# Memory attention on 64-row halves: normalised weights, and a result that comes out turned

### What does this kernel compute?

```python
MEM_HEADS = 4; MEM_HEAD_DIM = 64; MEM_LEN = 256

def _memory_attention(q, k, v):
    scores = jnp.einsum("bshd,bmhd->bhsm", q, k) * (MEM_HEAD_DIM ** -0.5)
    p = jax.nn.softmax(scores, axis=-1)
    out = jnp.einsum("bhsm,bmhd->bshd", p, v)
    return out.reshape(bsz, seq, MEM_WIDTH)
...
merged = (gate_r * (ret @ w_branch_ret[l]) + gate_s * (ssm @ w_branch_s5[l])
          + gate_m * (mattn @ w_branch_mem[l]))
h = h + merged @ w_out[l]
```

### Which lines change?

The masked copies of the queries give way to one plain copy, and each score matmul contracts over its own 64 rows; all four are issued together, the first head of each pair into one bank and the second into the other. A new step `anorm` takes the reciprocal of the sums on VectorE, behind `score`, and scales the exponentials on ScalarE ahead of their transposes. `amix` swaps its operands, so that its result comes out turned, each head in its own 64 rows of the bank; VectorE splits it at once, and the step `mturn` is gone.

```diff
# PE_STEPS
-... ("mix",), ("amix",), ("gate", 4), ("mturn",), ("rturn",), ("y",)
+... ("mix",), ("amix",), ("gate", 4), ("rturn",), ("y",)
# DVE_STEPS
-("ascore", 0), ("ascore", 1), ("score",), *low("g", 1, 4), *low(("gate", 4), 0, 4), ("g", 7), ("mix",), ("amix",), ("retained",), *low(("gate", 5), 0, 3), ("mturn",), ("rturn",),
+("ascore", 0), ("ascore", 1), ("score",), ("anorm",), *low("g", 1, 4), *low(("gate", 4), 0, 4), ("g", 7), ("mix",), ("amix",), ("retained",), *low(("gate", 5), 0, 3), ("rturn",),
# ACT_STEPS
-("ascore", 0), ("ascore", 1), ("aturn", 0), ("aturn", 1)
+("ascore", 0), ("ascore", 1), ("anorm", 0), ("anorm", 1), ("aturn", 0), ("aturn", 1)
...
# ScalarE
             elif k == "ascore":
-                mp = s[1]
-                act.wait_ge(max_ready, mp + 1)
-                for h2 in range(2):
-                    hd = 2 * mp + h2
-                    i = act.activation(psc[:, hd, :], bank(s)[:, MEM * h2:MEM * (h2 + 1)], ACT.Exp, ...)
+                act.wait_ge(max_ready, s[1] + 1)
+                for mp in range(2):
+                    hd = 2 * mp + s[1]
+                    i = act.activation(psc[:, hd, :], bank(s)[:, MEM * mp:MEM * (mp + 1)], ACT.Exp, ...)
                 i.then_inc(misc_out["act"], 1)
+            elif k == "anorm":
+                act.wait_ge(pinv_ready, 1)
+                for hd in range(2 * s[1], 2 * s[1] + 2):
+                    i = act.activation(psc[:, hd, :], psc[:, hd, :], ACT.Copy, scale=pinv[:, hd:hd + 1])
+                i.then_inc(anorm_done, 1)
# TensorE
             elif k == "ascore":
-                ps = free(s)
+                if s[1]:
+                    continue
+                both = [free(("ascore", h2)) for h2 in range(2)]
                 read_out(pe, ("uturn",))
                 read_out(pe, ("mk",))
-                for h2 in range(2):
-                    mm = pe.matmul(ps[:, MEM * h2:MEM * (h2 + 1)], qmz[:, 2 * s[1] + h2, :], km[:, s[1], :], start=True, stop=True)
-                mm.then_inc(misc_full, 1)
+                for mp in range(2):
+                    for h2 in range(2):
+                        rows = slice(MD * h2, MD * (h2 + 1))
+                        mm = pe.matmul(both[h2][:, MEM * mp:MEM * (mp + 1)], memory_q[rows, mp, :], km[rows, mp, :], start=True, stop=True)
+                        if mp:
+                            mm.then_inc(misc_full, 1)
             elif k == "aturn":
-                read_out(pe, ("ascore", s[1]))
+                pe.wait_ge(anorm_done, s[1] + 1)
...
             elif k == "amix":
-                for hd in range(MH):
+                for mp in range(2):
                     for mt in range(2):
-                        mm = pe.matmul(ps[:, MD * hd:MD * (hd + 1)], p_t[:, 2 * hd + mt, :], vm[:, mt, MD * hd:MD * (hd + 1)],
-                                       start=mt == 0, stop=mt == 1)
+                        for h2 in range(2):
+                            hd = 2 * mp + h2
+                            mm = pe.matmul(ps[MD * h2:MD * (h2 + 1), P * mp:P * (mp + 1)], vm[:, mt, MD * hd:MD * (hd + 1)], p_t[:, 2 * hd + mt, :],
+                                           start=mt == 0, stop=mt == 1, skip_group_check=True)
                 mm.then_inc(misc_full, 1)
-            elif k == "mturn":
-                pe.wait_ge(mo_done, 1)
-                turn(s, [tile(mo, i) for i in range(2)])
# VectorE
             elif k == "uturn":
...
-                for mp in range(2):
-                    i = tt(qmz[:, 2 * mp:2 * mp + 2, :], bank(s)[:, (2 + mp) * P:(3 + mp) * P].unsqueeze(1).to_broadcast([P, 2, P]),
-                           col("pair").unsqueeze(2).to_broadcast([P, 2, P]), ALU.mult)
+                i = dve.tensor_copy(memory_q[:, :, :], bank(s)[:, SW:2 * SW].rearrange("p (a t) -> p a t", a=2))
             elif k == "ascore":
                 by_pe(dve, s)
-                part = slice(2 * mp, 2 * mp + 2)
+                part = slice(s[1], MH, 2)
...
+            elif k == "anorm":
+                read_out(dve, ("ascore", 1))
+                dve.reciprocal(pinv, psum_).then_inc(pinv_ready, 1)
             elif k == "amix":
-                by_pe(dve, s)
-                read_out(dve, ("ascore", 1))
-                dve.wait_ge(x_ready, 2)
-                link(dve.reciprocal(pinv, psum_))
-                tt(mo[:, :].rearrange("p (h d) -> p h d", h=MH), bank(s)[:, 0:SW].rearrange("p (h d) -> p h d", h=MH),
-                   pinv.unsqueeze(2).to_broadcast([P, MH, MD]), ALU.mult).then_inc(misc_out["dve"], 1)
-                read_out(dve, s)
-                dve.sem_inc(mo_done, 1)
-            elif k == "mturn":
                 by_pe(dve, s)
                 src = bank(s)[:, 0:SW].rearrange("p (a t) -> p a t", a=2)
                 out_done(s, pair_out(mo_hl[:, :, 0, :], mo_hl[:, :, 1, :], src))
```

More of the change, by code:

```diff
@@ L145 @@
     ("q", 7), ("bu", 1), ("state", 5), ("state", 6), ("qkturn", 1), ("v", 7), ("qkturn", 0), ("ascore", 0), ("ascore", 1), ("score",),
-    ("g", 7), ("aturn", 0), ("aturn", 1), ("mix",), ("amix",), ("gate", 4), ("mturn",), ("rturn",), ("y",), ("gate", 5), ("yturn",),
+    ("g", 7), ("aturn", 0), ("aturn", 1), ("mix",), ("amix",), ("gate", 4), ("rturn",), ("y",), ("gate", 5), ("yturn",),
     ("br", 0, 2), ("glu",), ("br", 0, 1), ("br", 1, 2), ("br", 1, 1), ("br", 0, 0), ("br", 1, 0), ("gturn", 0), ("gturn", 1), ("out_half", 0),
@@ L160 @@
     *low(("gate", 3), 3, 4), *low("q", 0, 1), ("gm", 4), ("gm", 5), ("gm", 6), ("gm", 7), ("carry",), *low("q", 1, 3), ("scan", 0),
-    *low("q", 3, 4), *low("g", 0, 1), ("q", 7), ("scan", 1), ("ascore", 0), ("ascore", 1), ("score",), *low("g", 1, 4),
-    *low(("gate", 4), 0, 4), ("g", 7), ("mix",), ("amix",), ("retained",), *low(("gate", 5), 0, 3), ("mturn",), ("rturn",),
+    *low("q", 3, 4), *low("g", 0, 1), ("q", 7), ("scan", 1), ("ascore", 0), ("ascore", 1), ("score",), ("anorm",), *low("g", 1, 4),
+    *low(("gate", 4), 0, 4), ("g", 7), ("mix",), ("amix",), ("retained",), *low(("gate", 5), 0, 3), ("rturn",),
     *low(("gate", 5), 3, 4), ("y",), *low(("br", 0), 0, 4), *low(("br", 1), 0, 4), ("glu",), ("br", 0, 2), ("br", 0, 1),
@@ L174 @@
     ("u", 7), ("gate", 0), ("gate", 1), ("gate", 2), ("gate", 3), ("state", 6), ("qkturn", 1), ("v", 7), ("qkturn", 0), ("ascore", 0), ("ascore", 1),
-    ("aturn", 0), ("aturn", 1), ("g", 7), ("gate", 4), ("y",), ("gate", 5), ("yturn",), ("glu",), ("gturn", 0), ("gturn", 1),
+    ("anorm", 0), ("anorm", 1), ("aturn", 0), ("aturn", 1), ("g", 7), ("gate", 4), ("y",), ("gate", 5), ("yturn",), ("glu",), ("gturn", 0), ("gturn", 1),
     ("hnorm",), ("wq", 0), ("score2", 0), ("wq", 1), ("score2", 1), ("wq", 2), ("score2", 2), ("wq", 3), ("score2", 3), ("sel", 0), ("xe",),
@@ L209 @@
 MISC_READER = {"bturn": "dve", "lturn": "act", "memrow": "dve", "uturn": "dve", "gm": "dve", "qkturn": "act",
-               "score": "dve", "mix": "dve", "rturn": "dve", "ascore": "act", "aturn": "act", "amix": "dve", "mturn": "dve",
+               "score": "dve", "mix": "dve", "rturn": "dve", "ascore": "act", "aturn": "act", "amix": "dve",
                "y": "dve", "yturn": "act", "glu": "dve", "gturn": "dve", "hturn": "dve", "score2": "act"}
@@ L369, in build_program @@
     um = at("nh", 4096, "um", [P, 2, 4, P])
-    qmz = at("cs", 0, "qmz", [P, 4, P])
+    memory_q = at("cs", 0, "memory_q", [P, 2, P])
     d_row = at("xf", 2048, "d_row", [P, SW])
@@ L386, in build_program @@
     ssm_hl = at("m", 11264, "ssm_hl", [P, 2, 2, P], BF16)
-    mo = at("m", 12288, "mo", [P, SW])
-    mo_hl = at("m", 13312, "mo_hl", [P, 2, 2, P], BF16)
+    mo_hl = at("cs", 1024, "mo_hl", [P, 2, 2, P], BF16)
     ws = at("lam", 0, "ws", [P, 2, 2, HALF])
@@ L464, in build_program @@
         sem(n) for n in ("tanh_g", "gg_done", "ret_sq", "ret_rs", "ret_done", "rethl_ready"))
-    max_ready, mo_done, mohl_ready, merged_done = sem("max_ready"), sem("mo_done"), sem("mohl_ready"), [sem(f"merged_done{i}") for i in range(2)]
+    max_ready, pinv_ready, anorm_done, mohl_ready, merged_done = sem("max_ready"), sem("pinv_ready"), sem("anorm_done"), sem("mohl_ready"), [sem(f"merged_done{i}") for i in range(2)]
     mer_done, hsq_done, hrs_done = sem("mer_done"), sem("hsq_done"), sem("hrs_done")
@@ L837, in _ @@
             elif k == "ascore":
-                mp = s[1]
-                act.wait_ge(max_ready, mp + 1)
-                for h2 in range(2):
-                    hd = 2 * mp + h2
-                    i = act.activation(psc[:, hd, :], bank(s)[:, MEM * h2:MEM * (h2 + 1)], ACT.Exp, bias=nb[:, hd:hd + 1],
-                                       scale=MD ** -0.5, accum_out=psum_[:, hd:hd + 1])
-                i.then_inc(misc_out["act"], 1)
+                act.wait_ge(max_ready, s[1] + 1)
+                for mp in range(2):
+                    hd = 2 * mp + s[1]
+                    i = act.activation(psc[:, hd, :], bank(s)[:, MEM * mp:MEM * (mp + 1)], ACT.Exp, bias=nb[:, hd:hd + 1],
+                                       scale=MD ** -0.5,
```

(4 more changed lines are left out.)

### What does the profiler show before the change?

The page is one execution under the profiler, slowest core; times in us unless marked ns, Lnnn a source line. Parts: engine busy times, 40 slices in busy tenths (PEclk is TensorE's granted clock), DMA queues, the critical chain, the costliest instruction groups (busy, mean ns, idle before and its releaser), DMA issues.

```text
span 667.5 us, 6443 instructions; the slowest of 8 cores (661.7 to 667.5 us)
## 1 busy us (share of the span) xinstructions
PE 529.0 (79%) x2018; PEld 272.0 (41%) x2018; DVE 461.6 (69%) x1175; ACT 161.1 (24%) x368; POOL 189.9 (28%) x186
## 2 busy tenths in 40 slices
PE   3999998999989898895957757657757758657765
PEld 1474585554555458842423323223223323223322
DVE  4959989779799966359585485485486385486335
ACT  4775732000122002232121021021021021021112
POOL 0027100000592003232532333333433433323400
PEclk9999999999989899897997787797877787887898
DMA  7996383348967675999999999999999999999993
GB/s 225 317 309 204 131 288 134 126 137 283 319 208 254 212 268 168 311 342 335 344 345 326 341 337 338 347 339 332 337 342 341 345 327 341 336 340 346 332 344 150
DMA packets 34738, 191.90 MB, mean 287 GB/s; under 512 B 3984, under 2 KB 4240, under 8 KB 17424
## 3 DMA queue, kind: packets, MB, share of 16 engines
q0 software_dynamic: 18432, 134.23, 58.9%
q1 hardware_dynamic: 15696, 56.52, 25.5%
q10 hardware_dynamic: 576, 0.74, 0.5%
HBM read 190.95 MB, written 0.52 MB: 287 GB/s over the span
## 4 chain that ended last, share of the span: by engine, by line
PE 35%; DVE 25%; DMA 23%; issue 12%; ACT 3%; POOL 1%; SPq 0%; POOLq 0%; DVEq 0%; ACTq 0%
DMA rows<-in_experts,idx 21%; PE main L949 10%; PE main L907 6%; PE main L908 6%; PE main L909 6%; PE main L1132 5%; DVE wf L1225 4%; DVE junk L1592 3%; DMA x_turned<-in_x_turned 1%; DVE match L1578 1%; DVE match L1579 1%; DVE chosen L1580 1%; POOL rows L698 1%; PE misc L1140 1%; DVE apart L1225 1%
## 5 line engine op out<-in xcount | busy, mean ns | idle before, releaser
L949 PE MATMUL main<-rows,diag 128*128 128x512 f32 x508 | 263.4, 681 | 107.6 <-ACT diag L725 107.5
L1592 DVE CUSTOM_DVE_ANT_0 junk<-rows,x_expert 128x1024 f32<-128x1024 f32 x128 | 153.9, 1224 | 122.1 <-DMA rows<-in_experts,idx 121.8
L949 PEld LDWEIGHTS main<-rows,diag 128*128 128x128 f32 x508 | 109.1, 220 | 261.9 <-issue 132.0
L698 POOL DMA_INDIRECT rows<-in_experts,idx x128 | 138.6, 1083 | 248.0 <-PE main L949 193.4
L907 PE MATMUL main<-w,x_turned 128*128 128x512 bf16 (+1 forms) x192 | 68.3, 356 | 13.5 <-DVE w L1221 10.2
L908 PE MATMUL main<-w,x_turned 128*128 128x512 bf16 (+1 forms) x192 | 68.3, 356 | 0.0
L909 PE MATMUL main<-w,x_turned 128*128 128x512 bf16 (+1 forms) x192 | 68.1, 355 | 0.0
L881 ACT ACTIVATE gel<-hid 128x4 f32<-128x4 f32 (+2 forms) x37 | 7.6, 205 | 244.8 <-DVE hid L1592 244.8
L1225 DVE TENSOR_TENSOR wf<-wf 128x1024 bf16<-128x1024 f32 x44 | 58.0, 1408 | 0.4
L725 ACT ACTIVATE diag<-con,fac 128x128 f32<-128x128 f32 x127 | 41.0, 390 | 8.2 <-DVE fac L1184 8.2
L637 POOL TENSOR_SCALAR stat<-stat 128x1 f32<-128x1 f32 (+2 forms) x11 | 8.0, 725 | 99.2 <-ACT x_rows L744 51.1
(11 more groups left out here) (340 smaller groups left out, 632.3 us busy)
## 6 DMA issues: line engine op xcount, KB each, us to landing
wf<-in_weights SPq DMA_DIRECT2D x44, 512.0 KB, 7.5
wf<-in_weights SPq DMA_DIRECT2D x4, 2048.0 KB, 9.9
stage<-in_weights SPq DMA_DIRECT2D x20, 256.0 KB, 9.6
x_turned<-in_x_turned SPq DMA_DIRECT2D x8, 512.0 KB, 8.0
x_rows<-in_x_rows SPq DMA_DIRECT2D x8, 512.0 KB, 10.5
more_stage<-in_weights SPq DMA_DIRECT2D x12, 256.0 KB, 10.1
apart<-in_weights SPq DMA_DIRECT2D x4, 512.0 KB, 6.0
rows<-in_experts,idx POOLq DMA_INDIRECT x128, 22.0
```

Source lines behind the costliest of these rows:

```text
L698: pool.indirect_dma_start(buf[n % NBUF][:, :], None, ins["experts"], bass.IndirectOffsetOnAxis(idx[:, n:n + 1], 0)).then_inc(got[n % NBUF] ...
L949: mm = pe.matmul(sum_ps[j][:, :], diag[:, n % 8, :], buf[n % NBUF][:, D + j * HALF:D + (j + 1) * HALF], start=False, stop=n == LAST - 1)
L1592: dve.tensor_tensor_reduce(junk[:, n % 2, :], buf[n % NBUF][:, 0:D], xe[:, :], 1.0, 0.0, ALU.mult, ALU.add, hid[:, n:n + 1]).then_inc(dott ...
```

### What were the times without the change?

| | before |
|---|---|
| median of 3 runs | 669.1 us (668.05 to 669.26) |
| the profiled execution | 669.31 us, span of its slowest core 667.5 us (cores 661.7 to 667.5) |
| TensorE matmul busy in the span | 529.0 us (79%) |
| VectorE busy in the span | 461.6 us (69%) |
| ScalarE busy in the span | 161.1 us (24%) |
| 190 to 200 us: TensorE, VectorE, ScalarE busy | 10.00, 9.86, 1.66 us |
| 216 to 226 us: TensorE, VectorE, ScalarE busy | 10.00, 9.79, 0.38 us |

### Faster or slower?

Change in run time: -0.4%.

The changed kernel takes 666.56 us (median of 6 runs, against 668.89 us for the kernel before in the same comparison): ratio 0.996, interval 0.9945 to 0.9975, so it is faster by about 0.4%, outside the range given. One disturbed run of the six, 697.37 us, is in the median and not in the ratio.

What follows compares the result with a forecast made beforehand. The prediction took VectorE, working almost without a break between 177 and 231 us, to set the time. Its terms, +0.8 - 0.98, gave about -0.2 us, passed on to the end: 668.9 us, range 667.1 to 670.2.

Steps and rivals of the forecast that it cites:

- the offset that did not come: On VectorE behind the score: a new wait and the reciprocal were to add 0.8 us, set against 0.98 us saved.
- What bounds the stage: Between 177 and 231 us: VectorE's order sets the time; TensorE work saved ahead only lengthens its 2.58 us wait.
- The split, 0.98 us: VectorE's split of the turned result, moved into a 0.81 us wait for GpSimd's factors: the whole 0.98 us saved.
- The reciprocal, plus 0.8 us: VectorE, ahead of the weights' low parts: about 0.55 us new wait and 0.25 us reciprocal with hand-over, 0.8 us later.
- Passed on to the end unchanged: From the stage to the kernel's end: the sum, about -0.2 us, was to reach the end as it stood.
- The way it was said to become slower: At the scores: heads don't overlap, TensorE's clock stays low, late projection outweighs the split: 670.8 us; slower given 0.14.

### Why was the prediction too high: the offset that did not come, and what was not passed on unchanged?

The main cause of the measured gain (666.56 against 668.89 us, ratio 0.996) is that VectorE splits the turned result of the memory attention into its high and low parts while it would wait for the factors from GpSimd that scale the retention, and no longer later, just ahead of the high part of the turned retention, where VectorE has no idle time. With this split alone put back, and all else of the change kept, the kernel took 668.61 us, no faster than the kernel before (668.67 us, ratio 0.9999). With the turned result alone in the kernel before, nothing normalised, it took 666.93 us (668.75 us before; ratio 0.9982, interval 0.9963 to 1.0001, so by itself not quite clear of the noise).

- **What bounds the stage.** The prediction said that VectorE's order sets the time and that TensorE's saved work is worth nothing. For TensorE's saved work the runs agree: with the score matmuls back on 128 rows, 0.76 us more of TensorE, the changed kernel took 666.61 us; and with the split put back late but all of TensorE's shorter work kept, nothing was gained (668.61 us). That VectorE's order always sets the time is less true. TensorE did take the lead on four of the eight cores of the changed kernel, where its granted clock fell (0.74 to 0.86 in the mean from 1 us after VectorE's first maximum over the scores to `g`, 1.00 on the other four): there `g`, the projection that VectorE multiplies into the retention, was taken up 13.2 to 14.4 us after that maximum, and 12.4 to 12.5 us on the other four (core 2: granted clock 0.70 from 185.0 to 196.4 us, where it was 1.00 before).
- **The split, 0.98 us.** It said that the split moves into a wait of 0.81 us for GpSimd and so comes off whole. That was right: the stretch it left, from the scaling of the retention to the high part of the turned retention, went from 5.4 to 4.3 us in the mean of the cores. The term was a little small: from the start of the split at 207.37 to the next instruction at 208.47 the rows of the kernel before have 1.10 us. In the changed kernel the split, 0.88 us from its start at 198.74 to 199.62, fits because the reciprocal and the multiplication, 0.63 us, left the same place; 0.56 us of waiting remain.
- **The reciprocal, plus 0.8 us.** The prediction added this for the reciprocal and its wait, now ahead of the seven low parts of the weights. This is the first step that failed, and the larger one. VectorE did wait 0.50 us for the last exponentials and started its seven low parts 0.67 us later. But the prediction took their length as fixed, and it was not: it fell from 10.4 to 8.8 us. Before, they started while a GpSimd product was under way, and the first two took 1.83 and 2.42 us where the others took 1.4; after, they started 0.10 us ahead of GpSimd's next instruction and held it off for 9.77 us. The row for it was in the profile of the kernel before: one GpSimd product of 8.58 us beside others of 1.26 us. The retention was scaled 0.4 us sooner in the mean, not 0.8 us later.
- **This is no gain of its own.** With GpSimd held back in the kernel before, the seven also took 8.8 us, and the kernel 669.72 us (ratio 1.0009, interval 0.9996 to 1.0022): GpSimd gave its factors so late that what VectorE had gained went into waiting for them. With the split put back late in the changed kernel, the seven took 8.8 us on seven of eight cores and the retention was scaled 0.5 us sooner than before, and the kernel was no faster (668.61 us). With the early reciprocal alone in the kernel before, the seven took 9.8 us and the kernel 669.85 us (1.001, interval 0.9996 to 1.0025); without the reciprocal in the changed kernel it took 666.67 us. So the true price of the reciprocal and its wait is about nothing, as far as these times can tell.
- **Passed on to the end unchanged.** The prediction passed the stage's saving on to the end as it stood. This is the second step that failed. TensorE waits for VectorE ahead of the transposes of the merged result; the prediction counted this idle time only as room for TensorE's own saved work. What VectorE saves shortens it, from 2.94 to 1.07 us on core 0. Behind it that core's granted clock was 0.61 in 5 us before and 1.00 after, and the stretch from the low part of the first half of merged to the second half of h took 13.4 and 12.1 us. In the mean over the cores it was 13.3 and 12.6 us; with the turned result alone 12.3, with the split put back 13.4. That the lower clock costs this time is read from these rows: core 0's first four transposes of merged took 1.11 us before, at a granted clock of 0.50, and 0.66 us after, at 1.00, and in the 5 us TensorE started 15 matmuls at 0.61 and 21 at 1.00. That the shorter idle time keeps the clock up is the author's estimate and not shown: core 0 agrees, 0.61 behind the longer idle time and 1.00 behind the shorter, but core 2 of the changed kernel had 0.75 in the 5 us behind an idle time of 0.92 us.
- **The sum with what was measured**, from the first maximum to the second half of h: 0.4 and 1.1 us less, 0.6 us more on the way to merged (nearly half of it on core 5, where VectorE waited 1.70 and 0.73 us for TensorE at a granted clock of 0.83), 0.8 us less in the last stretch: 1.7 us of 61.1. The kernel's median moved by 2.3 us. Of the rest 0.4 us lies ahead of the stage, in the mean of the profiled cores; no run ties it to the change. In the three other kernels with the early split the stage alone is 2.2 to 2.3 us shorter than before, and their times are 1.8 to 2.1 us shorter.
- **The way it was said to become slower** (scores that don't overlap, a late projection behind a low clock) half came: the scores did overlap, 1.13 us where 128 rows take 1.89, the wait behind them grew from 2.24 to 2.87 us, and the projection was late on four cores; but the time fell.

What stays open is the size of the clock's share. It was 0.8 us between the two profiled executions, and 0.3 to 1.0 us below the kernel before in the other kernels with an early split; but with GpSimd held back, where the split is late, that stretch also took 12.6 us, with no gain in time. In the changed kernel without its reciprocal one core of eight had the full clock there, and it took 666.67 us all the same. No run keeps TensorE busy there and changes nothing else.

### What carries over to other kernels?

A small step on a full engine is best put where that engine waits for another one; look for such a wait ahead of it in the same order, and count its room with what else leaves or enters it. The length of an elementwise run on VectorE need not be a constant where GpSimd works beside it, here 8.8 to 10.4 us for the same seven low parts, and what the shorter run gains can be given back if VectorE soon needs what GpSimd was making: with GpSimd held back the seven took 8.8 us and the kernel 669.72 us (668.75 us before). A saving of 1 us on the engine that TensorE waits for may be worth more than 1 us: here 1.0 us off VectorE went with 2.0 us off the kernel. Before the saving is passed on as it stands, look at the granted clock behind such a wait: here it was 1.00 on four of the eight cores with the change and on none without it.

### What did the runs show of the hardware?

- VectorE's low parts (tensor_tensor on 128x1024) and GpSimd's tensor_tensor on 128x512 took longer beside each other: GpSimd's took 1.26 to 1.28 us with no low part beside it and 8.51 to 9.77 us beside a run of them; VectorE's low part took 1.4 us, and 1.83 to 2.42 us when GpSimd was in first. At the second low part either got in: GpSimd before (2.42 us), VectorE in the changed kernel without reciprocal (1.4 us). At the same lead of about 0.1 us VectorE kept GpSimd out on all eight cores of the changed kernel, on seven with the split put back, on six with the scores on 128 rows, and on none with the early reciprocal alone.
- The fp32 score matmuls on separate halves of the rows overlap: four scores over 64 rows, eight records of 0.38 us in the median, took 1.13 us; over 128 rows, one behind the other, eight records of 0.38 us took 1.89 us; the granted clock was 1.00 in both.
- A row of TensorE holds some of its neighbour's: the bf16 matmuls of the kernel before at 178.77 and 178.98 us, 0.21 us apart, took 0.38 us each.
